# One gather for an expert's u and v row, with the weights made per pair of slots on ScalarE

**Profiler page.** One profiled execution on the slowest core, in us unless ns is written; L12 is line 12 of the kernel. 1 busy time (PEld: TensorE's weight loads), 2 busy tenths in 40 slices (PEclk: granted clock), 3 DMA queues, 4 the chain that ended last, 5 costly groups with the idle time before them and its releaser, 6 DMA issues.

```text
span 3859.7 us, 25966 instructions
## 1 busy us (share of the span) xinstructions
PE 2487.8 (64%) x8260; PEld 1507.2 (39%) x8260; DVE 2761.8 (72%) x5325; ACT 434.2 (11%) x896; POOL 2451.0 (64%) x2057
## 2 busy tenths in 40 slices
PE   8969001797489746876688646776679631353477
PEld 7846001574246215753355226652345210111132
DVE  3232888647866988877878878867778878768744
ACT  2111000111101101011111011111111000000011
POOL 0000388447864777777865777777765778777764
PEclk9979555898699977997799978987799965676699
DMA  4403499799998999999999999999999998999996
GB/s 160 158 22 120 153 341 336 257 354 344 336 390 318 355 347 401 375 405 345 357 405 348 349 355 393 379 388 337 348 405 340 349 375 312 365 389 409 403 369 238
DMA packets 392681, 1266.94 MB, mean 328 GB/s; under 512 B 40656, under 2 KB 42080, under 8 KB 392032
## 3 DMA queue, kind: packets, MB, share of 16 engines
q0 software_dynamic: 294912, 1073.87, 74.1%
q1 hardware_dynamic: 97632, 191.42, 13.4%
HBM read 1263.05 MB, written 2.10 MB: 328 GB/s over the span
## 4 chain that ended last, share of the span: by engine, by line
PE 36%; POOL 32%; DMA 11%; issue 9%; DVE 8%; ACT 2%; SPq 2%; POOLq 0%; DVEq 0%; ACTq 0%
POOL ring L589 32%; PE pp L1398 11%; PE pv L1329 8%; DMA ring<-in_peer_v_dram,idx_c 6%; PE pp L1522 6%; PE pp L1490 5%; DVE ring L878 2%; PE pp L1381 2%; DMA wbuf<-in_w_out_dram 2%; DMA dall<-in_d_skip_dram 1%; DMA ring<-in_peer_u_dram,idx_c 1%; SPq L519 1%; DVE arena L1023 1%; DMA wbuf<-in_w_ple_gate_dram 1%; PE pm L1409 1%
## 5 line engine op out<-in xcount | busy, mean ns | idle before, releaser
L589 POOL DMA_INDIRECT ring<-in_peer_u_dram,idx_c x1024 | 1280.4, 1250 | 862.9 <-DVE idx_c L920 435.0
L589 POOL DMA_INDIRECT ring<-in_peer_v_dram,idx_c x1024 | 1169.4, 1142 | 507.2 <-issue 280.1
L1329 PE MATMUL pv<-ring,diag 128*128 128x512 f32 x1792 | 1014.9, 702 | 734.6 <-DMA ring<-in_peer_v_dram,idx_c 642.5
L878 DVE SCALAR_TENSOR_TENSOR ring<-ring,xf 128x1024 f32<-128x1024 f32 x1024 | 1226.5, 1224 | 208.3 <-DMA ring<-in_peer_u_dram,idx_c 202.5
L1329 PEld LDWEIGHTS pv<-ring,diag 128*128 128x128 f32 x1792 | 359.9, 215 | 1308.7 <-DMA ring<-in_peer_v_dram,idx_c 631.1
L886 DVE SCALAR_TENSOR_TENSOR h<-ring,gl,h 128x1024 f32<-128x1024 f32 x576 | 740.2, 1285 | 154.7 <-DMA ring<-in_peer_v_dram,idx_c 137.7
L1398 PE MATMUL pp<-xnT,wbuf 128*128 128x256 f32 x2816 | 637.1, 388 | 23.2 <-DMA wbuf<-in_w_in_dram 23.1
L1398 PEld LDWEIGHTS pp<-xnT,wbuf 128*128 128x128 f32 x2816 | 549.0, 195 | 123.2 <-issue 47.2
L1344 PE MATMUL pp<-ident,arena 128*128 128x128 f32 x160 | 33.6, 397 | 350.8 <-DVE arena L931 350.8
L1490 PE MATMUL pp<-wbuf,arena 128*128 128x512 f32 x512 | 233.3, 615 | 10.7 <-DMA wbuf<-in_w_out_dram 10.7
L1522 PE MATMUL pp<-xnT,wbuf 128*128 128x256 f32 x1024 | 230.9, 382 | 1.1 <-ACT xnT L652 1.1
(11 more groups left out here) (203 smaller groups left out, 1762.8 us busy)
## 6 DMA issues: line engine op xcount, KB each, us to landing
wbuf<-in_w_in_dram SPq DMA_DIRECT2D x44, 2048.0 KB, 16.1
wbuf<-in_w_out_dram SPq DMA_DIRECT2D x16, 2048.0 KB, 18.9
wbuf<-in_peer_wq_dram SPq DMA_DIRECT2D x16, 2048.0 KB, 19.5
ring<-in_peer_u_dram,idx_c POOLq DMA_INDIRECT x1024, 6.8
ring<-in_peer_v_dram,idx_c POOLq DMA_INDIRECT x1024, 6.6
wbuf<-in_w_ple_gate_dram SPq DMA_DIRECT2D x6, 2048.0 KB, 24.2
arena<-in_peer_keys_dram SPq DMA_DIRECT2D x4, 1024.0 KB, 22.6
h<-in_x_dram SPq DMA_DIRECT2D x1, 2048.0 KB, 7.6
```

Of the source, the lines that this page charges most:

```text
L589: g.indirect_dma_start(out=ring[:, slot % RING, :], out_offset=None, in_=u_rows if who == "u" else v_rows, in_offset=bass.IndirectOffsetOn ...
L878: v.scalar_tensor_tensor(out=ring[:, slot % RING, :], in0=ring[:, slot % RING, :], scalar=1.0, in1=xf[:, b, :], op0=ALU.mult, op1=ALU.mult ...
L1329: mm = t.matmul(pv[:, n * NW:(n + 1) * NW], diag[:, q % 2, j, :], ring[:, slot % RING, n * NW:(n + 1) * NW], start=first, stop=last)
```

**Starting point.**

| | before |
|---|---|
| time, median of 3 runs | 3879.76 us (3863.53 to 3895.33) |
| the profiled execution's own time | 3861.46 us |
| span of the profile | 3859.7 us |
| mean granted TensorE clock | 0.818 |
| busy: PE / DVE / ACT / POOL | 2487.8 / 2761.8 / 434.2 / 2451.0 us |
| HBM read | 1263.05 MB, 328 GB/s over the span |
| first gather issued | at 437.0 us |

**Reference program.**

```python
def block(xb):                                   # 128 tokens
    ...
    eidx = (i1 * PEER_KEYS + i2).reshape(t, PEER_HEADS * PEER_TOPK)
    gate = jax.nn.softmax(tv, axis=-1).reshape(t, PEER_HEADS * PEER_TOPK)
    ue = jnp.take(u, eidx, axis=0)               # (128 tokens, 128 slots, 1024)
    ve = jnp.take(v, eidx, axis=0)
    act = jax.nn.gelu(jnp.einsum('tkd,td->tk', ue, xb))
    return jnp.einsum('tk,tkd->td', (gate * act).astype(xb.dtype), ve)
```

**Modification.** The two tables are laid side by side (`peer_uv`, one row of 8 KB, made outside the kernel), and one gather fetches both rows of a slot. The ring has 9 places of 8 KB per partition instead of 14 of 4 KB; a place is free again when the v row has been used. The list of entries runs over pairs of slots: the u row of slot 0, the two v rows of the pair before, the u row of slot 1, then "weigh", in which ScalarE alone makes the two weights. Odd slots go to TensorE, even ones to VectorE (512 each in all), with one diagonal per row in four places. Some background calls are moved to later stages, LEAD is 70 instead of 116, and the scratch space for software DMA descriptors is 4096 bytes per partition.

```diff
-LEAD = 116
+LEAD = 70
...
+GROUP = 2
 def on_tensor(b, k):
-    return any(b == b_ and k0 <= k < k1 and (k - k0) % period % step == 0 and (k - k0) % period // step < n
-               for b_, k0, k1, period, step, n in SHARES)
+    return k % 2 == 1
...
+    for g, (b, k0) in enumerate(pairs):
+        row("u", b, k0)
+        if g:
+            add_up(*pairs[g - 1])
+        for k in range(k0 + 1, k0 + GROUP):
+            row("u", b, k)
+        out.append(("weigh", b, k0, 0, g + 1))
+    add_up(*pairs[-1])
...
-    RING = 14
+    RING = 9
...
+    after = {u: f"in{u + 1}.0" for u in range(U_OUT)}
...
-        ring = sb("ring", [P, RING, D])
+        ring = sb("ring", [P, RING, 2 * D])
...
                     g.indirect_dma_start(
-                        out=ring[:, slot % RING, :], out_offset=None, in_=u_rows if who == "u" else v_rows,
+                        out=ring[:, buffer(bgt, slot), :], out_offset=None, in_=uv_rows,
                         in_offset=bass.IndirectOffsetOnAxis(ap=idx_c[:, b, k:k + 1], axis=0),
-                    ).then_inc(row_in[slot % RING].sem, 16)
+                    ).then_inc(row_in[buffer(bgt, slot)], 16)
...
+                        if who == "weigh":
+                            x = act[:, b, k:k + GROUP]
+                            s.wait_ge(used["u"].sem, used["u"].at(bgt, b * P + k + GROUP))
+                            s.activation(poly[:, :], x, ACT.Square, scale=math.sqrt(GELU_A)).then_inc(s_sca, own.one())
+                            s.wait_ge(s_sca, own.n)
+                            s.activation(poly[:, :], poly[:, :], ACT.Identity, scale=2.0 * GELU_C,
+                                         bias=two_c[:, :]).then_inc(s_sca, own.one())
+                            s.wait_ge(s_sca, own.n)
+                            for j in range(GROUP):
+
+                                m = s.activation(sig[:, j:j + 1], poly[:, j:j + 1], ACT.Relu, scale=x[:, j:j + 1],
+                                                 bias=top_arg[:, :])
+                            m.then_inc(s_sca, own.one())
+                            s.wait_ge(s_sca, own.n)
+                            s.activation(sig[:, :], sig[:, :], ACT.Exp, scale=-1.0, bias=top_arg[:, :]).then_inc(s_sca, own.one())
+                            for j in range(GROUP):
+                                s.activation(raw[:, j:j + 1], x[:, j:j + 1], ACT.Copy,
+                                             scale=gate_c[:, b, k + j:k + j + 1]).then_inc(s_sca, own.one())
+                            s.wait_ge(s_sca, own.n)
+                            s.activation(sig[:, :], sig[:, :], ACT.Ln, bias=1.0).then_inc(s_sca, own.one())
+                            s.wait_ge(s_sca, own.n)
+                            s.activation(sig[:, :], sig[:, :], ACT.Exp, scale=-1.0).then_inc(s_sca, own.one())
+                            s.wait_ge(s_sca, own.n)
+                            for j in range(GROUP):
+                                m = s.activation(gl[:, b, k + j:k + j + 1], sig[:, j:j + 1], ACT.Copy,
+                                                 scale=raw[:, j:j + 1])
+                            m.then_inc(w_done.sem, 1)
+                            s.wait_ge(w_done.sem, w_done.at(bgt, nth))
+                        elif who == "tensor":
+
+                            s.wait_ge(used["tensor"].sem, used["tensor"].at(bgt, nth - TILES))
+                            s.activation(diag[:, (nth - 1) % TILES, :], ident[:, :], ACT.Copy,
+                                         scale=gl[:, b, k:k + 1]).then_inc(diag_done.sem, 1)
...
                 for i in range(2):
-                    background(f"in{U_GC + i}.3")
+                    background(after[U_GC + i])
                     s.wait_ge(proj.sem, proj.at(turn, pos0 + U_GC + i + 1))
...
                         elif who == "vector":
 
-                            v.wait_ge(row_in[slot % RING].sem, row_in[slot % RING].at(bgt, 16 * (slot // RING + 1)))
-                            if nth > 1:
-                                v.wait_ge(used["vector"].sem, used["vector"].at(bgt, nth - 1))
-                            v.scalar_tensor_tensor(out=h_of(bg_half, b), in0=ring[:, slot % RING, :],
+                            v.wait_ge(w_done.sem, w_done.at(bgt, slot // GROUP + 1))
+                            v.wait_ge(used["vector"].sem, used["vector"].at(bgt, nth - 1))
+                            v.scalar_tensor_tensor(out=h_of(bg_half, b), in0=ring[:, buffer(bgt, slot), D:2 * D],
                                                    scalar=gl[:, b, k:k + 1], in1=h_of(bg_half, b), op0=ALU.mult,
...
-    nc = _bacc.Bacc("TRN2", target_bir_lowering=False, num_devices=1)
+    nc = _bacc.Bacc("TRN2", target_bir_lowering=False, num_devices=1, dynamic_dma_scratch_size=4096)
```

More of the change, by code:

```diff
@@ L12 @@
+import math
 from contextlib import ExitStack
@@ L27 @@
 LN_TOP = 2.0 ** 63
+TOP_ARG = 43.0
 GELU_C = 0.7978845608028654
@@ L54, in one, with add_up @@
         return 1
-SHARES = [(0, 0, 64, 8, 2, 4), (0, 64, 128, 16, 4, 4), (1, 0, 128, 8, 2, 4)]
+GROUP = 2
 def on_tensor(b, k):
-    return any(b == b_ and k0 <= k < k1 and (k - k0) % period % step == 0 and (k - k0) % period // step < n
-               for b_, k0, k1, period, step, n in SHARES)
+    return k % 2 == 1
 def expert_rows():
-    out, slot = [], 0
+    out = []
     count = {"u": 0, "vector": 0, "tensor": 0}
+    pairs = [(b, k) for b in range(2) for k in range(0, P, GROUP)]
     def row(kind, b, k):
-        nonlocal slot
         who = "u" if kind == "u" else ("tensor" if on_tensor(b, k) else "vector")
         count[who] += 1
[L78 to L102, removed]
+        out.append((who, b, k, b * P + k, count[who]))
+    def add_up(b, k0):
+        for k in range(k0, k0 + GROUP):
+            row("v", b, k)
+        if k0 + GROUP == P:
+            out.append(("add", b, 0, 0, 0))
+    for g, (b, k0) in enumerate(pairs):
[6 more added lines that the diff above has]
+    add_up(*pairs[-1])
     return out, count
@@ L124, in trunk @@
 def trunk(nc, x, p, norm_mix_w, w_in, conv_w, mconv_w, mconv_b, dt_bias, a_log, d_skip, conv_norm_w,
-          ssd_norm_w, w_out, norm_ffn_w, peer_wq, peer_keys, peer_u, peer_v, norm_ple_w, w_ple_gate,
+          ssd_norm_w, w_out, norm_ffn_w, peer_wq, peer_keys, peer_uv, norm_ple_w, w_ple_gate,
           w_ple, final_norm_w, out):
@@ L140, in trunk @@
     XT = mconv_b.shape[1] // P
-    PH, KEYS, EXPERTS = peer_keys.shape[2] // 2, peer_keys.shape[3], peer_u.shape[1]
+    PH, KEYS, EXPERTS = peer_keys.shape[2] // 2, peer_keys.shape[3], peer_uv.shape[1]
     TOPK = 16
@@ L188, in trunk, with buffer, landed @@
     vector_rows = [sum(e[0] == "vector" and e[1] <= b for e in entries) for b in range(HB)]
[L190 to L196, removed]
+    GROUPS = 2 * P // GROUP
+    user_of = {e[3]: (e[0], e[4]) for e in entries if e[0] in ("vector", "tensor")}
+    def buffer(bgt, slot):
+        return (bgt * 2 * P + slot) % RING
+    def landed(bgt, slot):
+        return 16 * ((bgt * 2 * P + slot) // RING + 1)
+    TILES = 4
+    assert n_rows["tensor"] % TILES == 0
     embed_stages = [("e_norm.a", 5), ("e_norm.b", 5), ("e_norm.c", 4), ("e0.0", 4), ("e0.1", 4), ("e1", 3), ("e1s", 2),
@@ L205, in trunk @@
         mix_stages += [(f"in{u}.{m}", 2) for m in range(TPU)]
-        if u >= U_Z:
-            mix_stages += [(f"z{u - U_Z}s", 2)]
-    mix_stages += [("cum0", 2), ("cum1", 2)]
+        if u == U_Z + 1:
+            mix_stages.insert(-3, ("z0s", 2))
+    mix_stages += [("cum0", 2), ("z1s", 2), ("cum1", 2)]
+    after = {u: f"in{u + 1}.0" for u in range(U_OUT)}
+    after[U_Z + 1] = "cum0"
+    after[U_OUT - 1] = "ssd0a"
+    after.update({U_OUT + i: f"out{i + 1}.0" if i < 3 else "norm1.a" for i in range(4)})
+    after.update({U_Q + i: f"q{i + 1}.0" if i < 3 else "score" for i in range(4)})
     mix_stages += [(f"in{u}.{m}", 2) for u in range(U_GB, U_OUT) for m in range(TPU)]
@@ L214, in trunk @@
     mix_stages += [(f"top{b}.{j}", 5) for b in range(HB) for j in range(TOP_STAGES)] + [("end", 1)]
-    last_stages = [(f"last{b}.{x}", 12) for b in range(HB) for x in "abcdef"] + [("wait", 420)]
-    last_stages += [(f"last{HB}.{x}", 15) for x in "abcdef"] + [("end", 60)]
+    last_stages = [(f"last{b}.{x}", 12) for b in range(HB) for x in "abcdef"] + [("wait", 300)]
+    last_stages += [(f"last{HB}.{x}", 15) for x in "abcdef"] + [("end", 180)]
     lead_stages = [(name, w if name.startswith("top1") else 0) for name, w in mix_stages]
@@ L224, in trunk @@
     assert first_done <= UPTO["last"]["wait"]
-    assert LEAD <= P
+    assert LEAD <= entries.index(("u", 1, 0, P, P + 1))
     with ExitStack() as c:
@@ L314, in trunk @@
         si = sb("si", [P, HB, J, TOPK], U32)
-        sif = sb("sif", [P, J, TOPK])
+        sif = region(3, [J, TOPK])
         tv = sb("tv", [P, PH, TOPK])
@@ L329, in trunk @@
         gate_c = sb("gate_c", [P, HB, SLOTS])
-        diag = sb("diag", [P, 2, 4, P])
+        diag = sb("diag", [P, TILES, P])
```

(86 more changed lines are left out.)

**Forecast.** The prediction took the DMA engines to bound the kernel behind the first 437 us. It took 143 us, 5% of the gather queue's time, from 3879.76 us to get 3740 us, range 3600 to 3920.

**After the run.** Change in run time: +10.8%.

The changed kernel takes 4292.84 us (4291.18 to 4297.74, 4 runs) against 3873.30 us before (4 runs in the same comparison). The ratio is 1.108 with a 95% interval of 1.103 to 1.113: the change makes the kernel slower by 420 us.

The account below looks back on a forecast made before the run.

Parts of the forecast that it names:

- What bounds the kernel before: After the first 437 us, DMA engines bind: gather queue 2860 us plus weight queue 517 us, 3377 of 3423 us.
- What the merged gather is worth: On the gather queue: half the gathers and fewer packets, same bytes, gain 5% of its time, 143 us.
- GpSimd's halved issuing: On GpSimd: issue time halves, but it already runs ahead of the DMA, so nothing was counted.
- The length of the weight chain: On ScalarE, per pair of slots: small steps that make the weights, about 2 us.
- the seven dependent steps: Small ScalarE operations in each pair's weight chain, 0.203 us each, with four more that overlap.
- its 4.8 us: Time per pair when its rows are there: weight chain, v row, u row and accumulator read; DMA needs 5.6 us.
- The sum for VectorE: 512 pairs make 2460 us, plus VectorE's other work 712 us: 3170 us, inside the DMA's time with little slack.
- The way to the other side: Strongest way to a slower kernel: projection copies hold ScalarE, weights late, DMA idles 7%, about 4000 us; slower by over 1%: 0.25.

**Why the prediction was wrong.**

**The main cause.** The forecast was 3740 us, a gain; the changed kernel took 4292.84 us, against 3873.30 us before. It is slower because VectorE and ScalarE wait for each other in most of the 512 pairs of slots. The list of entries puts only one u row (1.3 us) between the moment VectorE hands a pair to ScalarE and the moment it needs that pair's weights, and the weights take 2.91 us. VectorE waits 912 us for weights in all. With nothing changed but the order, both u rows ahead of the two v rows, that wait fell to 171 us and the kernel to 3837.82 us, 455 us less; with the weight chain cut to one step (the gelu left out) and the order as it was, it fell to 104 us and the kernel to 3795.09 us.

**What bounds the kernel before: right, with a sum that was too full.** The prediction said that behind the first 437 us, in which no gather runs, the DMA is full: 3377 us of packet time in 3423 us. Between first and last gather its share was 0.96, and VectorE and TensorE waited for rows. But the sum took the weight queue's packets of the whole execution, and the DMA was busy for 0.32 of the first 400 us, some 128 us, before any gather ran. In the 3385 us of the gathers it was busy for about 3250 us (0.96).

**What the merged gather is worth: right in kind, 143 us forecast, 100 us measured.** With both u rows first, one gather of 8 KB rows against two of 4 KB is 3837.82 against 3938.09 us. The prediction put the gain down to fewer packets and counted nothing for GpSimd's halved issuing; which of the two carries it was not tried. The changed kernel could not show it, because there the DMA was no longer the limit: with half the bytes gathered it took 4284.21 us, as good as unchanged.

**The length of the weight chain: wrong, 2 us forecast, 2.91 us measured.** The prediction priced the seven dependent steps at 0.203 us each, from a ScalarE operation whose scale and bias are constants, and let four more overlap. In the change most steps take scale or bias from memory: the trace has 0.203 us with neither, 0.296 us with one operand of 128 by 1 and 0.379 us with two (L633). At their own durations the seven steps make 1.87 us instead of 1.42 us. The other 1.04 us are the four steps, which overlap only in part, and the gaps between steps; the forecast left 0.58 us for them. A round without foreground work (the rest of the layers) then took 5.41 us where 4.8 us were forecast, by estimate 312 us over 512 pairs; the terms that the prediction named for its 4.8 us, 2, 1.285 and 1.31, make 4.6 us. The Trainium skill's page "ScalarE: Activation LUTs", section "What ACT_TABLE_LOAD costs", has 186 ns plus 0.833 ns per element for an ACTIVATE with immediate scale and bias, and about 93 ns for each pointer operand. By these figures one element and two operands take 373 ns, an estimate; the trace agrees, with 379 ns measured.

**The sum for VectorE: wrong, the step that let the sign slip.** The prediction added 512 rounds and VectorE's other busy time, 712 us, to 3170 us, and set that beside the DMA's time as if it fitted, "with little slack". It counted the other work as busy time only. VectorE also waits for TensorE and ScalarE in its foreground work, and the profile of before already held that. These are the first 400 us and the stretch of gathers of the kernel before, then that stretch of the changed kernel (length, then busy time of TensorE, its weight loads, VectorE, ScalarE and GpSimd, then clock, DMA share and GB/s):

```profile
0.00:400.00 400.00, 338.22 (x1517) 273.11 (x1517) 126.41 (x414) 60.54 (x85) 1.22 (x9) 0.92 0.32 111
...
437.00:3822.00 3385.00, 2126.01 (x6685) 1224.21 (x6686) 2587.92 (x4756) 365.45 (x794) 2449.77 (x2048) 0.81 0.96 361
...
437.00:4264.00 3827.00, 2534.89 (x6951) 1350.74 (x6952) 2463.72 (x4639) 1807.79 (x6482) 1333.76 (x1024) 0.78 0.84 319
```

That stretch of before, less VectorE's busy time and its waits for rows, leaves 457 us, most of it waits for TensorE and ScalarE; its other busy time in the stretch, without u and v rows, is 538 us. With both and the 4.8 us of the forecast the stretch would be 2460 + 538 + 457 = 3455 us, longer than the 3385 us that it took; with the 5.41 us of the trace it would be 3765 us, not far from the 3827 us measured. These are estimates. By them the missing waits take the room away, and the longer round makes most of the loss. The table takes the stretch from the first gather to the last of three kernels (us; "other waits" is what remains):

| VectorE in the stretch of gathers | before | changed | changed, both u rows first |
|---|---|---|---|
| length | 3385 | 3827 | 3368 |
| busy | 2588 | 2464 | 2458 |
| waits for rows | 340 | 10 | 216 |
| waits for weights | none shown | 912 | 171 |
| other waits | 457 | 441 | 523 |

Before, the waits for rows were the slack of a kernel that follows its DMA. The change used that slack up (340 to 10 us) and then made the stretch longer. A slower TensorE does not explain the loss: its mean granted clock was 0.818 before, 0.796 in the changed kernel and 0.838 with both u rows first, but the other waits, in which those for matmuls lie, did not grow with the change.

**The way to the other side: it came, by another door.** The prediction named weights that come late, full places and a DMA that idles 7% of 3423 us, about 4000 us, and blamed projection copies that hold ScalarE; its own terms, 3879.76 and 240 us, make 4120 us. The DMA share fell by 12 points, from 0.96 to 0.84. ScalarE was mostly not held but idle: it spent 1491 us waiting for VectorE's sums. The places of the ring did fill, as GpSimd waited 2406 us for a free one against 357 us before, but they were not the limit: with seven places instead of nine the kernel took 4298.32 us, as good as unchanged.

**Left open.** With both u rows first the kernel is 0.8% faster than before, though the merged gather alone is worth 2.5% in it; with two gathers and that order it is 1.7% slower than before. So something else in the change (the pair-wise weights, the ring, the moved stages, LEAD, the scratch space) still costs time that the order does not give back; with the short weight chain the kernel is at 3795.09 us. Which of them it is was not tried.

**What to carry to other kernels.**

When work moves from once per block to once per small group, it can become a round trip between two engines that each follow their list in order, as here: count the other engine's chain against the work that the waiting engine has in its list between handing over and needing the answer, and if it is shorter, move independent work in between before anything else is resized. When testing whether a new load on an engine fits beside a bound such as the DMA, add that engine's present waits that are not for the bound to its busy time; busy time alone makes it look free. A wait that ends on the other engine on both sides (VectorE for ScalarE, ScalarE for VectorE) with no engine and no queue full was the sign of the loop here.

**What the runs showed of the hardware.**

Half the bytes did not take half the packet time here: with 536.94 MB gathered by the changed kernel the gather queue's packets took 1717 us (40.1% of 4282.5), with 1073.81 MB 2814 us (65.5% of 4296.0). The same 1073.81 MB in 8 KB rows took 2665 us of packet time where the DMA was fuller (69.4% of 3839.7, both u rows first), 5% less than in the changed kernel. So the DMA share of a kernel that waits did not say how much room was left.

GpSimd's issue of one gather took about as long for 8 KB rows as for 4 KB rows: 932 ns at the least in the kernel before and in the changed one, 1302 against some 1200 ns in the mean. So half as many gathers cost about half: 1334 us busy against 2450 us.
